# Expert row gathers and scatters of one fixed height, with the row table filled in strides of four, in a hybrid encoder block with a 64-expert layer

**Trace summary.** The page is one execution under the profiler, slowest core; times in us unless marked ns, Lnnn a source line. Parts: engine busy times, 40 slices in busy tenths (PEclk is TensorE's granted clock), DMA queues, the critical chain, the costliest instruction groups (busy, mean ns, idle before and its releaser), DMA issues. The chain is left out here.

```text
span 1420.1 us, 17021 instructions
## 1 busy us (share of the span) xinstructions
PE 1186.0 (84%) x5606; PEld 608.1 (43%) x5606; DVE 393.9 (28%) x753; ACT 239.4 (17%) x368; POOL 161.1 (11%) x291
## 2 busy tenths in 40 slices
PE   7999999999949997888777878787787878888870
PEld 6888888888823332223222322232232223222220
DVE  6755555564731111111111111111111111111115
ACT  6433223332201111001100110011011001100111
POOL 1000000000011211111111111111111111111101
PEclk9999999999969999999999999999999999999995
DMA  8533333335289999999999999999999999999964
GB/s 295 217 102 91 89 92 100 89 103 193 84 347 403 408 406 412 411 403 414 408 411 411 415 412 418 413 418 416 415 408 413 411 405 413 409 417 412 416 275 178
DMA packets 75858, 459.86 MB, mean 324 GB/s; under 512 B 13248, under 2 KB 13248, under 8 KB 26560
## 3 DMA queue, kind: packets, MB, share of 16 engines
q1 hardware_dynamic: 70560, 451.23, 80.1%
q0 software_dynamic: 5280, 8.40, 1.8%
HBM read 453.63 MB, written 10.81 MB: 327 GB/s over the span
## 5 line engine op out<-in xcount | busy, mean ns | idle before, releaser
L670 PE MATMUL bank<-ring,arena 128*64 128x512 f32 x2048 | 500.4, 638 | 165.1 <-DMA ring<-in_w_up 163.0
L670 PEld LDWEIGHTS bank<-ring,arena 128*64 128x64 f32 x2048 | 152.7, 145 | 510.1 <-issue 306.7
L694 PE MATMUL y_ps<-ring,arena 128*64 128x512 f32 x1024 | 233.8, 598 | 3.2 <-ACT arena L830 1.0
L1109 DVE COPY arena<-bank 128x512 f32<-128x512 f32 x64 | 44.3, 692 | 684.6 <-PE bank L658 684.6
L520 PE MATMUL bank<-ring_r 128*128 128x512 f32 x640 | 200.0, 394 | 8.6 <-DVE ring_r L882 8.6
L830 ACT ACTIVATE arena<-bank 128x256 f32<-128x256 f32 x64 | 24.5, 383 | 650.2 <-PE bank L682 650.2
L520 PEld LDWEIGHTS bank<-ring_r 128*128 128x128 f32 x640 | 119.7, 189 | 32.7 <-issue 8.6
L520 PE MATMUL bank<-ring_r,arena_r 128*128 128x512 f32 x320 | 125.2, 391 | 0.0
L694 PEld LDWEIGHTS y_ps<-ring,arena 128*64 128x64 f32 x1024 | 69.3, 136 | 119.6 <-issue 115.1
L442 POOL DMA_INDIRECT y_rows<-arena,sca_idx x64 | 56.9, 889 | 547.1 <-issue 492.6
L1119 DVE COPY arena<-y_ps 64x512 f32<-64x512 f32 x64 | 44.3, 693 | 152.3 <-PE y_ps L694 152.3
(11 more groups left out here) (151 smaller groups left out, 633.5 us busy)
## 6 DMA issues: line engine op xcount, KB each, us to landing
ring<-in_w_gate SPq DMA_DIRECT2D x128, 1024.0 KB, 22.3
ring<-in_w_up SPq DMA_DIRECT2D x128, 1024.0 KB, 28.4
ring<-in_w_down SPq DMA_DIRECT2D x128, 1024.0 KB, 28.5
arena<-in_w_in SPq DMA_DIRECT2D x56, 512.0 KB, 3.6
ring<-y_rows SPq DMA_DIRECT2D x4, 1024.0 KB, 7.9
arena<-in_w_out SPq DMA_DIRECT2D x7, 512.0 KB, 3.3
ring<-in_xT SPq DMA_DIRECT2D x4, 512.0 KB, 6.8
resid<-in_x SPq DMA_DIRECT2D x1, 2048.0 KB, 7.8
```

The source lines that it names most:

```text
L670: last = pe.matmul(bank[b][k * CAP:(k + 1) * CAP, :], xs[b][:, c, :], ring[:, 3 * s + k, c * FE:(c + 1) * FE], start=(c == 0), stop=(c == ...
L694: last = pe.matmul(bank[4 + b][h * CAP:(h + 1) * CAP, :], hidT[:, c, :], ring[:, 3 * s + DOWN, c * D + h * HALF:c * D + (h + 1) * HALF], s ...
L1109: dve.tensor_copy(xs[b].rearrange("p c r -> p (c r)"), bank[6]).then_inc(xs_ready, 1)
```

**Timings so far.**

| what | before |
|---|---|
| median of three runs | 1421.7 us (1421.61 to 1422.94) |
| the profiled execution's own time | 1421.85 us |
| its span in the profile | 1420.1 us |
| PE busy | 1186.0 us (84%) |
| DVE / ACT / POOL busy | 393.9 / 239.4 / 161.1 us |
| DMA, mean over the span | 324 GB/s, 459.86 MB, 75858 packets |
| mean granted TensorE clock | 0.951 |

**Task.**

```python
def _hier_moe(h, w_rg, w_re, w_gate, w_up, w_down):
    g_idx = argmax(h @ w_rg)                                  # one of 8 groups
    e_logits = (h @ w_re) restricted to the 8 experts of group g_idx
    top_l, top_i = lax.top_k(e_logits, 2)
    gate = p_g * jax.nn.softmax(top_l, axis=-1)
    eid = g_idx * 8 + top_i                                   # 1024 assignments to 64 experts
...
    def expert_block(xe, e):                                  # xe: the rows of h sent to expert e
        hid = jax.nn.silu(xe @ w_gate[e]) * (xe @ w_up[e])    # 1024 x 512, twice
        return hid @ w_down[e]                                # 512 x 1024
...
    return sum over both experts of gate * expert row
# x = x + mixer(x);  x = x + _hier_moe(rmsnorm(x));  y = rmsnorm(x)
```

**Change tried.** The size classes go: VectorE no longer computes them, GpSimd no longer reads one and branches on it, and every gather and scatter has all 64 rows of the tile and 64 indices. The constant row `iota_r`, which says which rank a slot of the table takes, held 0, 1, 2, ... 63 and now holds 0, 16, 32, 48, 1, 17, 33, 49, ...: slot 4i + j takes rank i + 16j. The constant `turn` follows it, so that for odd experts slot 4i + j takes rank 15 - i + 16j. Everything else stays.

```diff
@@ -51,7 +51,6 @@
 FE = 512
 NF = FE // P
 CAP = 64
-SIZES = (CAP // 4, CAP // 2, CAP)
 MAXPASS = T // CAP
 SLOTS = 3
 UNIT = NC * FE
@@ -143,7 +142,6 @@
         tb_e = sb("tb_e", [CAP, NE])
         tok_tab = sb("tok_tab", [CAP, NE], U32)
         id_tab = sb("id_tab", [CAP, NE], U32)
-        total = sb("total", [1, NE])
         gat_idx = sb("gat_idx", [CAP, 2], U32)
         sca_idx = sb("sca_idx", [CAP, 2], U32)
 
@@ -179,9 +177,6 @@
 
         in_lo = [arena_r[:, k, :] for k in range(KINDS)] + [b_sp_r[:, :, :].rearrange("p a b -> p (a b)")]
 
-        over_1 = onehot[0:1, 0, :]
-        size_f = onehot[0:1, 1, :]
-        size_i = lg[0:1, 0:NE].bitcast(I32)
 
 
         bank = [ctx.enter_context(nc.psum_tensor(f"bank{i}", [P, 512], F32))[:, :] for i in range(4)]
@@ -237,7 +232,6 @@
         ye_free = [sem(f"ye_free{b}") for b in range(2)]
         pass_closed = sem("pass_closed")
         y_in = [sem(f"y_in{t}") for t in range(NT)]
-        totals = sem("totals")
         gf_in, weights_ready = sem("gf_in"), sem("weights_ready")
         comb0, comb1, fsq, fms, frs, out_ready, out_stored = (sem(n) for n in
             ("comb0", "comb1", "fsq", "fms", "frs", "out_ready", "out_stored"))
@@ -395,9 +389,10 @@
                                channel_multiplier=-1).then_inc(consts, 1)
             pool.iota(iota_e[:], pattern=[[1, NE]], base=0, channel_multiplier=0,
                       allow_small_or_imprecise_dtypes=True).then_inc(consts, 1)
-            pool.iota(iota_r[:], pattern=[[1, CAP]], base=0, channel_multiplier=0,
+
+            pool.iota(iota_r[:], pattern=[[1, 16], [16, CAP // 16]], base=0, channel_multiplier=0,
                       allow_small_or_imprecise_dtypes=True).then_inc(consts, 1)
-            pool.iota(turn[:], pattern=[[0, CAP // 16], [-2, 16]], base=15, channel_multiplier=0,
+            pool.iota(turn[:], pattern=[[-2, 16], [0, CAP // 16]], base=15, channel_multiplier=0,
                       allow_small_or_imprecise_dtypes=True).then_inc(consts, 1)
             pool.iota(idv[:].rearrange("p t k -> p (t k)"), pattern=[[P, NT], [T, 2]], base=1, channel_multiplier=1,
                       allow_small_or_imprecise_dtypes=True).then_inc(consts, 1)
@@ -420,32 +415,18 @@
                 pool.wait_ge(h2_stored[b], 16 * NT // 2)
 
 
-            def size_class(b):
-                return pool.value_load(size_i[0:1, bass.ds(b, 1)] if not isinstance(b, int) else size_i[0:1, b:b + 1],
-                                       min_val=0, max_val=2)
-
-            def by_size(size, move, s):
-                with pool.If(size > 1):
-                    move(s, SIZES[2])
-                with pool.Else():
-                    with pool.If(size > 0):
-                        move(s, SIZES[1])
-                    with pool.Else():
-                        move(s, SIZES[0])
-
-            def gather_rows(s, rows):
-                pool.indirect_dma_start(xg[s][0:rows, :], None, h2_dram,
-                                        bass.IndirectOffsetOnAxis(ap=gat_idx[0:rows, s:s + 1], axis=0),
+            def gather_rows(s):
+                pool.indirect_dma_start(xg[s], None, h2_dram,
+                                        bass.IndirectOffsetOnAxis(ap=gat_idx[:, s:s + 1], axis=0),
                                         bounds_check=T - 1, oob_is_err=False).then_inc(gathered[s], 16)
 
-            def scatter_rows(s, rows):
-                pool.indirect_dma_start(y_dram, bass.IndirectOffsetOnAxis(ap=sca_idx[0:rows, s:s + 1], axis=0),
-                                        ye[s][0:rows, :], None, bounds_check=2 * T - 1, oob_is_err=False
+            def scatter_rows(s):
+                pool.indirect_dma_start(y_dram, bass.IndirectOffsetOnAxis(ap=sca_idx[:, s:s + 1], axis=0),
+                                        ye[s], None, bounds_check=2 * T - 1, oob_is_err=False
                                         ).then_inc(scattered[s], 16)
 
             def gather(e, n, s):
 
-                size = size_class(e)
                 n_1 = pool.to_reg(n + 1)
                 free = pool.to_reg(n + 1)
                 pool.wait_ge(np_ready, 1)
@@ -456,10 +437,9 @@
                 for b in range(2):
                     pool.wait_ge(h2_stored[b], 16 * NT // 2)
                 pool.wait_ge(gidx_copied, n_1)
-                by_size(size, gather_rows, s)
+                gather_rows(s)
 
             def scatter(e, n, s):
-                size = size_class(e)
                 n_1, n_2 = pool.to_reg(n + 1), pool.to_reg(n + 3)
                 pool.tensor_copy(sca_idx[:, s:s + 1], id_tab[:, bass.ds(e, 1)] if not isinstance(e, int)
                                  else id_tab[:, e:e + 1]).then_inc(sidx_copied, 1)
@@ -467,7 +447,7 @@
                 pool.wait_ge(sidx_copied, n_1)
                 for h in range(2):
                     pool.wait_ge(ye_ready[h], n_2)
-                by_size(size, scatter_rows, s)
+                scatter_rows(s)
 
             def free_rows(i, s):
 
@@ -479,10 +459,9 @@
             n_pass = passes(pool)
             with pool.Fori(0, n_pass) as p:
                 n0, i0 = NE * p, (NE // 2) * p
-                tables, flags = pool.to_reg(2 * p + 2), pool.to_reg(4 * p + 5)
+                tables = pool.to_reg(2 * p + 2)
                 pool.wait_ge(np_ready, 1)
                 pool.wait_ge(tab_ready, tables)
-                pool.wait_ge(totals, flags)
                 for k in range(3):
                     gather(k, n0 + k, k % 2)
                 gather(3, n0 + 3, 1)
@@ -1088,7 +1067,6 @@
                     link(dve.tensor_scalar(thrm[:], thr[:], cmax[:], None, ALU.is_lt))
                     link(dve.tensor_reduce(npf[:], thrm[:], AX.X, ALU.add))
                     dve.tensor_copy(npi[:], npf[:]).then_inc(np_ready, 1)
-                    dve.tensor_copy(total[:], bank[7][0:1, NT * NE:(NT + 1) * NE]).then_inc(totals, 1)
                 for k in range(2):
                     link(dve.tensor_tensor_reduce(elm[:], bank[7][:, t * NE:(t + 1) * NE], onehot[:, k, :],
                                                   1.0, 0.0, ALU.mult, ALU.add, rank[:, t, k:k + 1]))
@@ -1125,13 +1103,6 @@
                 dve.tensor_scalar(iota_r[:], iota_r[:], float(CAP), None, ALU.add).then_inc(tab_step, 1)
                 dve.wait_ge(tab_ps, p + 1)
                 dve.tensor_copy(tb_v[:], bank[7][0:CAP, 0:NE]).then_inc(tab_step, 1)
-                dve.wait_ge(totals, 4 * p + 1)
-                dve.tensor_scalar(over_1, total[:], float(SIZES[1]), None, ALU.is_gt).then_inc(totals, 1)
-                dve.wait_ge(totals, 4 * p + 2)
-                dve.scalar_tensor_tensor(size_f, total[:], float(SIZES[0]), over_1, ALU.is_gt, ALU.add
-                                         ).then_inc(totals, 1)
-                dve.wait_ge(totals, 4 * p + 3)
-                dve.tensor_scalar(total[:], total[:], float(-CAP), None, ALU.add).then_inc(totals, 1)
                 dve.wait_ge(tab_step, 5 * p + 2)
 
                 dve.tensor_scalar(tb_e[:], tb_v[:], 0.5, float(OUT_OF_RANGE), ALU.is_lt, ALU.mult).then_inc(tab_step, 1)
@@ -1142,7 +1113,6 @@
                 dve.tensor_scalar(tb_e[:], tb_v[:], float(T) - 0.5, -float(T), ALU.is_gt, ALU.mult
                                   ).then_inc(tab_step, 1)
                 dve.tensor_copy(id_tab[:], tb_v[:]).then_inc(tab_ready, 1)
-                dve.tensor_copy(size_i, size_f).then_inc(totals, 1)
                 dve.wait_ge(tab_step, 5 * p + 5)
                 dve.tensor_tensor(tok_tab[:], tb_v[:], tb_e[:], ALU.add).then_inc(tab_ready, 1)
                 rows_out(n0, 0)
```

**Effect.** About level: a run takes 0.4% more time than it did.

The changed kernel takes 1426.85 us (median of 7 runs, 1426.26 to 1428.2), the kernel before 1421.61 us (7 runs, 1420.08 to 1422.94). The ratio is 1.004, with a 95% interval of 1.003 to 1.0049: slower by 5.2 us. The profiled execution took 1426.85 us, with a span of 1425.1 us against 1420.1 us.

What follows compares the result with a forecast made beforehand. The prediction took the expert stage as bound by the busiest of the 16 DMA engines. Terms of -3.5, +6.8 and -0.8 us summed to +2.5 us, giving 1424.0 us, with a range of 1414 to 1436.

Steps and rivals of the forecast that it cites:

- the sign: Whole kernel: slower was given a chance of 0.46, faster 0.26, within 0.2% 0.28.
- The reading that eight engines finish some 7 us late in the kernel before: End of the weight stream: share drops from 1.04 to 0.47 at 1368 us, read as eight engines some 7 us late.
- The step that the stride of four deals an expert's first 16 rows out one to an engine, -3.5 us: Gathers and scatters: ranks go one to an engine, so the late engines' 7 us spread over all, -3.5 us.
- the one-by-one deal: Rows dealt to engines in turn rather than in blocks: far worse, but the half-idle tail speaks against it; no chance given.
- the four-row deal: 64-row gathers and scatters: four neighbouring rows an engine, so a stride of four spreads the ranks; -3.5 us.
- The step that 4960 more skipped rows cost 22 ns each, +6.8 us: Software DMA queue: 6144 skipped rows instead of 1184, 310 more an engine at 22 ns each, +6.8 us.
- The step that the shorter start gives -0.8 us: Before the first gather: four VectorE operations, a load and branches less, -0.8 us.
- The ring: Start of the expert stage: the weight ring stands full while the first gather waits for the tables; part of the -0.8 us.
- The sum: Whole kernel: -3.5 us for the deal, +6.8 us for skipped rows and -0.8 us for the start, together +2.5 us.

**Why the sign was right and the reasons mostly wrong.**

**The main cause.** The changed kernel is slower because it puts an expert's first 32 rows in the slots 4i and 4i + 1 of the tile, and these lie on only eight of the 16 DMA engines. By the tokens of the experts and the deal that the packets show, eight engines move 115 to 127 data rows in each direction and the other eight 5 to 8; in the kernel before it is 72 to 78 and 49 to 57. These engines also carry their full share of the weights, and the stage is bound by the DMA engines (share 1.01 for 900 us), so the stage ends with the eight busy ones. With the same transfers and the same skipped rows, but the first 16 rows of an expert on 16 different engines (a stride of two), the kernel took 1411.27 us instead of 1426.85 us. Moving the odd experts alone to the other eight engines gave 1413.09 us.

**The reading that eight engines finish some 7 us late in the kernel before.** Right, and the landings confirm it: in the kernel before eight engines land the last weights at 1368.0 to 1370.5 us and eight at 1375.0 to 1380.4 us. Two neighbouring rows an engine, which the prediction took for the 32-row transfers, fit this too; no lone transfer of that size shows it by itself.

**The step that the stride of four deals an expert's first 16 rows out one to an engine, -3.5 us.** This is the step that failed. It took the deal of 32-row transfers (two neighbouring rows an engine) and stretched it to four neighbouring rows for 64. The 64-row transfer gives an engine two neighbouring rows and two more 32 rows on, a deal between blocks of four and the one-by-one deal, the only other one that the prediction weighed. So the term had the wrong sign: the tail at half share grew from about 8 to about 17 us, and the last weight landing moved 5.8 us later. With the plain order of slots at 64 rows the time was 1424.26 us; the four-row deal, with some 180 rows each way on its four busiest engines, would have made that run at least 15 us slower than the changed kernel.

**The step that 4960 more skipped rows cost 22 ns each, +6.8 us.** The count was exact (10240 packets in the software queue), the price too high. It was worked out as a remainder from a share rounded to a tenth of a per cent, and from an average rate for the data rows; in the packet records of the changed kernel a 4-byte packet, as a skipped row leaves one, lasts 9 to 10 ns and a data row 174 ns. With 3648 skipped rows fewer and the same deal the kernel took 1410.15 instead of 1411.27 us, 1.1 us less. That kernel had the size classes' code, and its weight stream resumed 0.9 us later; if this counts in full, the rows saved 2.0 us. In proportion the change's 4960 cost 1.5 to 2.7 us, an estimate from two runs whose intervals overlap; 310 an engine at 9 to 10 ns are about 3 us.

**The step that the shorter start gives -0.8 us.** The code did shrink: the first gather is issued 1.49 us after the table is written to SBUF (399.88 to 401.37 us) instead of 2.30 us (401.24 to 403.54), and the tables themselves are done 0.7 us sooner. But the first TensorE transpose, which waits for the gathered rows, starts 11.19 us after the VectorE copy of the table from PSUM begins in both kernels (before 399.36 to 410.55, after 398.71 to 409.90). The ring did not stand full meanwhile, as the prediction had it: in the kernel before the DMA share was 1.02 from 400 to 410 us and fell to 0.01 only at 417 us, so the gather ran beside weights. Sixty-four rows need not cost the lost microsecond: in the four other kernels without the size classes the same stretch took 10.13 to 10.38 us, and in the other one with them 11.14 us. The one with the odd experts on the other engines took 10.28 us, though its first gather has the same rows in the same slots as the changed kernel's. Why the changed kernel's trace lacks this gain stays open. Its weight stream did resume sooner: the first refill of the ring was issued 18.56 us after the copy instead of 19.71 us. The granted TensorE clock was 0.74 instead of 0.59 from 410 to 420 us, where it rises from half to full, so not all of these 1.15 us need be the missing code's. The term is thus somewhere between nothing and about the size that was forecast.

**The sum.** +2.5 us was forecast and +5.2 us measured. With 1.5 to 3 us for the skipped rows and 0 to 1.15 us for the start, 2 to 5 us of loss are left for the deal of the rows, where the prediction had a gain of 3.5 us. This error and the overpriced skipped rows have opposite signs and partly cancelled, so the right sign is luck.

**Why not 15 us.** The late half of the engines has 121 data rows each way on average in the changed kernel and 75 in the kernel before; 46 rows twice at 165 ns, the time of 4 KB at the weight stream's rate, would be 15 us. The median landing of the last weights on these eight moved by 9.3 us and the last one by 5.8 us. Most of the answer is on the side of the kernel before: one of its engines lands 3.5 us behind the next, and the kernel is 8 us slower than the one with the odd experts moved, whose 46 to 79 rows an engine are almost as unevenly dealt. What that surplus is stays open. Weight packets of 8 KB that last over 450 ns are most frequent in it, 1073 of them between 425 and 1360 us, nearly all within 1 us of a row's packet. But their number does not go with the time: it is 797 with the stride of two (1411.27 us), 268 where the odd experts were moved (1413.09 us), 939 where their rows were also put in neighbouring partitions (1414.64 us), and 625 in the changed kernel. The 16-row transfers of the kernel before, which none of the experiments has, put four engines at once on four neighbouring partitions; the ten rows of the lone scatter lasted up to 591 ns, twice the 279 to 309 ns of most rows at a stride of two and over three times the 159 to 184 ns at a stride of four. Neighbouring rows served by eight engines cost about 1.5 us. Sixteen-row transfers from partitions that are not neighbours weren't tried, so this stays a suspicion.

**What to carry to other kernels.**

When a stream of large transfers keeps every DMA engine busy, a small irregular transfer is not paid by its bytes but by the engine that gets most of them; count rows per engine over the whole stage, and read how rows are dealt from a lone transfer in the trace (which packets start together, and which start as another ends) before choosing an order. A deal seen at one transfer size must not be stretched to another. A share that stands at one half while a stream drains meant here that half of the engines had nothing left: two other constants made the changed kernel 15.6 us faster, which is 10 us below the kernel before.

**What the runs showed of the hardware.**

- An indirect transfer of 64 rows was dealt to the 16 engines as two neighbouring rows and two more 32 rows on. In lone scatters of ten rows eight engines started at once for slots 4i, five for slots 0 to 9 and ten for slots 2i.
- A row skipped by the bounds check still has a packet, of 4 bytes and 9 to 10 ns. It also shows in the HBM counters: 2480 more skipped rows in the gathers and as many in the scatters came with 10.16 MB more read and 10.16 MB more written. That is the full 4096 bytes for each, if a skipped gather row counts as read and a skipped scatter row as written; the two numbers are always equal here, so the runs don't tell them apart. 3648 of them cost 1.1 us, or 2.0 us with the start taken into account, 0.3 to 0.6 ns of the stage a row.
- The DMA share doesn't show engines that have run ahead: it is 1.01 in the changed kernel while the first and last engines are 20 us apart and this distance no longer grows. In that trace 136 weight packets last over 700 ns, up to 1.6 us, mostly away from the gathers and scatters. There are 75 in the kernel before and 59 in plain order at 64 rows, and at most 7 in the four kernels that took 1410 to 1415 us.
- Ten rows of 4 KB sent at once by themselves took 414 to 591 ns for six of the ten where four neighbouring partitions were read together, 279 to 309 ns for most with two of them, and 159 to 184 ns with one. The Trainium skill, page SBUF — State Buffer, section Door 1: The DMA port swizzle, says that four neighbouring partitions lie on one port of about 27 GB/s; four rows in 591 ns are 28 GB/s, which agrees.
